# A hybrid decoder layer on one core: the samples' choice of blocks moved from the start of the prompt's attention to its end

**Profile.** How to read it: one execution, slowest core, us unless ns; L and a number is a source line. 1 busy time by engine, 2 the same in 40 slices (tenths; PEclk the granted TensorE clock), 3 DMA queues, 4 the chain that set the end, 5 groups by cost and what they waited for, 6 DMA issues and landing times.

```text
span 2744.4 us, 52460 instructions
## 1 busy us (share of the span) xinstructions
PE 2609.6 (95%) x20033; PEld 2483.7 (90%) x20033; DVE 2006.3 (73%) x3170; ACT 1084.5 (40%) x1369; POOL 52.1 (2%) x106
## 2 busy tenths in 40 slices
PE   8999999997888989997999999999899999999996
PEld 8999999995555569986999999999899999999995
DVE  4788732326864455689888888888788888888897
ACT  3111111115864452455555555555433333333334
POOL 0000000000001100000000000000000000000000
PEclk9999999998999999997999999999999999999998
DMA  8776643316025647653555555555886556655532
GB/s 250 234 233 207 191 83 77 82 43 234 2 93 208 229 127 213 195 149 129 197 193 188 187 191 184 182 182 182 288 297 187 186 179 190 195 178 185 185 109 69
DMA packets 511167, 474.30 MB, mean 173 GB/s; under 512 B 49276, under 2 KB 461140, under 8 KB 500278
## 3 DMA queue, kind: packets, MB, share of 16 engines
q1 hardware_dynamic: 505818, 405.80, 47.2%
q0 software_dynamic: 4608, 67.11, 6.4%
q10 hardware_dynamic: 652, 0.18, 0.0%
HBM read 384.48 MB, written 96.80 MB: 175 GB/s over the span
## 4 chain that ended last, share of the span: by engine, by line
PE 62%; DVE 6%; DMA 3%; issue 2%; ACT 2%; SPq 1%; DVEq 0%; ACTq 0%; POOL 0%; POOLq 0%
PE ps L2368 47%; PE ps L2297 7%; DMA sg<-in_cache_slc,idx 2%; PE ps L2245 1%; PE ps L2145 1%; PE ps L2135 1%; DMA w_s<-in_w_mlp 1%; PE ps L2197 1%; DVE pS L1437 1%; DVE w_sl L1592 1%; PE ps L2210 1%; PE ps L2223 1%; PE ps L2159 1%; SPq L536 1%; ACT pT L863 0%
## 5 line engine op out<-in xcount | busy, mean ns | idle before, releaser
L997 ACT ACTIVATE w_sh<-w_s 128x1024 fp32r<-128x1024 f32 (+1 forms) x512 | 473.2, 948 | 788.5 <-PE ps L2368 514.8
L2368 PE MATMUL ps<-f_b,w_sh 128*128 128x288 f32 x3584 | 714.3, 295 | 13.3 <-DVE y_t L1841 7.6
L1592 DVE TENSOR_TENSOR w_sl<-w_s,w_sh 128x1024 fp32r<-128x1024 f32 (+1 forms) x512 | 554.6, 1089 | 123.3 <-ACT w_sh L997 122.9
L2368 PEld LDWEIGHTS ps<-f_b,w_sh 128*128 128x128 f32 x3584 | 574.4, 189 | 16.2 <-issue 15.5
L2368 PE MATMUL ps<-f_b,w_sl 128*128 128x288 f32 x1792 | 527.0, 294 | 0.0
L2368 PE MATMUL ps<-h_u,w_sh 128*128 128x288 f32 x2560 | 516.2, 296 | 10.9 <-DVE h_u L1731 10.6
L2368 PEld LDWEIGHTS ps<-h_u,w_sh 128*128 128x128 f32 x2560 | 413.0, 190 | 12.3 <-issue 7.0
L2368 PE MATMUL ps<-h_u,w_sl 128*128 128x288 f32 x1280 | 377.9, 295 | 0.0
L754 ACT ACTIVATE w_hi<-w_raw 128x2048 fp32r<-128x2048 f32 x77 | 147.7, 1919 | 556.9 <-PE ps L1993 467.2
L2368 PEld LDWEIGHTS ps<-f_b,w_sl 128*128 128x128 f32 x1792 | 338.9, 189 | 0.0
L1993 PE MATMUL ps<-x_hi,w_hi 128*128 128x288 f32 x1440 | 310.6, 297 | 1.5 <-DVE x_lo L1141 1.5
(11 more groups left out here) (285 smaller groups left out, 3097.8 us busy)
## 6 DMA issues: line engine op xcount, KB each, us to landing
w_s<-in_w_mlp SPq DMA_DIRECT2D x512, 256.0 KB, 3.8
f_scratch<-f_st SPq DMA_DIRECT2D x32, 2016.0 KB, 8.8
f_b<-f_scratch SPq DMA_DIRECT2D x56, 1152.0 KB, 8.2
w_raw<-in_w_in SPq DMA_DIRECT2D x90, 512.0 KB, 5.1
w_raw<-in_w_out SPq DMA_DIRECT2D x128, 128.0 KB, 2.9
w_raw<-in_w_out SPq DMA_DIRECT2D x32, 512.0 KB, 4.3
x_r<-x_scratch SPq DMA_DIRECT2D x32, 288.0 KB, 4.3
wb<-in_cache_win SPq DMA_DIRECT2D x8, 1024.0 KB, 7.1
```

Source lines behind the costliest of these rows:

```text
L997: nc.scalar.activation(w_sh[m][:, :, :], blocks, ACT.Copy).then_inc(z_h[m], 1)
L1592: nc.vector.tensor_tensor(w_sl[m][:, :, :], blocks, w_sh[m][:, :, :].bitcast(F32), ALU.subtract).then_inc(z_l[m], 1)
L2368: last = nc.tensor.matmul(ps[:, bank, 0:TH], w[b][:, at_, cols], acts(k, x), start=(start and n == 0), stop=(stop and n == 2), skip_group_ ...
```

**Starting point.**

| what | value |
|---|---|
| median of 3 runs | 2745.22 us |
| lowest and highest run | 2739.02 and 2748.52 us |
| the profiled execution's own time | 2746.16 us |
| its span | 2744.4 us |
| mean granted TensorE clock | 0.979 |
| busy share of the span | TensorE 95%, VectorE 73%, ScalarE 40%, GpSimd 2% |
| chain that ended last, by engine | TensorE 62%, VectorE 6%, DMA 3%, ScalarE 2% |

**Task.**

```python
s_c = jnp.einsum('bqgrd,bngd->bgrqn', q, k_cmp) * scale
p_c = masked_softmax(s_c, cmask)
o_cmp = jnp.einsum('bgrqn,bngd->bqgrd', p_c.astype(v_cmp.dtype), v_cmp)
imp = jnp.sum(p_c, axis=2)
score = jnp.where(forced, FORCED_SCORE, jnp.where(cand, imp, -FORCED_SCORE))
_, sel = lax.top_k(score, n_sel)              # n_sel = 16; 8 blocks in a prompt, 33 in a sample
...
return gates[..., 0:1] * o_cmp + gates[..., 1:2] * o_sel + gates[..., 2:3] * o_win
...
mix = jnp.einsum('bte,ed->btd', jnp.concatenate([attn, conv_out], axis=-1), w_out)
```

**Patch.** The selection on VectorE is cut into five steps, called at the end of the prompt's attention: three before the last addition to the mix and two behind it. `s_b` 8 now says that the importance has been copied out of bank 6, and `s_b` 9 that the samples' output is in `mix`. The samples' compressed output stands in banks 4 to 7 in place of 2 to 5, and the last compressed output of the prompt in bank 2 in place of 7. ScalarE scales the first two queries among its copies, without waiting for `s_b`. TensorE waits for `s_a` 12 before the first score products, and for `s_b` 9 only behind them. Four small tiles get other places in SBUF.

```diff
-        vals = at("vals", X0 + 24960, [P, NB, 40])
+        vals = at("vals", W0 + 38912, [P, NB, 40])
...
-        m8 = at("m8", X0 + 27648, [P, NB, 8])
-        m5 = at("m5", X0 + 27904, [P, NB, 8])
-        pcts = at("pcts", X0 + 26368, [P, 2, P])
+        m8 = at("m8", W0 + 40192, [P, NB, 8])
+        m5 = at("m5", W0 + 40448, [P, NB, 8])
+        pcts = at("pcts", X0 + 18176, [P, 2, P])
...
+            act.wait_ge(s_one, 7)
+            cmp_out(0, 1, 4)
+            p_q(0, 0)
             act.wait_ge(s_one, 10)
-            for r in range(R):
-                cmp_out(r, 1, (4, 0, 1, 7)[r])
+            for r in range(1, R):
+                cmp_out(r, 1, (4, 0, 1, 2)[r])
+            p_q(1, 0)
...
             act.sem_inc(s_pe, 1)
-            act.wait_ge(s_b, 8)
-            p_q(0, 0)
-            p_q(1, 0)
             p_exp(0, 0)
...
-            dc(nc.vector.tensor_copy(vals[:, :, 1:NBLK - 1], ps[:, 6, 0:NB * NBLK].rearrange("p (b n) -> p b n", b=NB)[:, :, 1:NBLK - 1]))
-            dc.wait()
+            nc.vector.tensor_copy(vals[:, :, 1:NBLK - 1],
+                                  ps[:, 6, 0:NB * NBLK].rearrange("p (b n) -> p b n", b=NB)[:, :, 1:NBLK - 1]).then_inc(s_b, 1)
...
-            each(lambda b, row: nc.vector.max(m8[:, b, :], row))
-            each(lambda b, row: nc.vector.match_replace(row, m8[:, b, :], row, -2.0))
-            each(lambda b, row: nc.vector.max(m5[:, b, :], row))
...
+            def select(step):
+
+                if step == 0:
+                    dve.wait_ge(s_b, 8)
+                    each(lambda b, row: nc.vector.max(m8[:, b, :], row))
+                elif step == 1:
+                    each(lambda b, row: nc.vector.match_replace(row, m8[:, b, :], row, -2.0))
+                elif step == 2:
+                    each(lambda b, row: nc.vector.max(m5[:, b, :], row))
+                    dc(nc.vector.memset(m5[:, :, NSEL - FORCED - 8:8], -1.0))
+                    dc.wait()
+                elif step == 3:
+                    each(lambda b, row: nc.vector.match_replace(row, m5[:, b, :], row, -2.0))
+                else:
+                    dc(nc.vector.tensor_scalar(mb[:, :, :], vals[:, :, 0:NBLK], -1.5, NEG, ALU.is_gt, ALU.mult))
+                    dc.wait()
+                    dc(nc.vector.memset(mb[:, :, 0:1], 0.0))
+                    dc(nc.vector.memset(mb[:, :, NBLK - 1:NBLK], 0.0))
+                    dc.wait()
...
-                            ps[half, 2:6, x:x + 32].rearrange("p j (r t) -> p j r t", r=R)))
+                            ps[half, 4:8, x:x + 32].rearrange("p j (r t) -> p j r t", r=R)))
...
                 p_dve(r, r == R - 1)
+            select(0)
+            select(1)
+            select(2)
             p_out(1, R - 1)
+            select(3)
+            select(4)
...
-            pe.wait_ge(s_a, 5)
+            pe.wait_ge(s_a, 6)
             for r in range(1, R):
-                last = cmp_pv(r, 1, (4, 0, 1, 7)[r])
+                last = cmp_pv(r, 1, (4, 0, 1, 2)[r])
             last.then_inc(s_one, 1)
             pe.wait_ge(s_a, 9)
+            pe.wait_ge(s_b, 8)
...
-                        last = nc.tensor.matmul(ps[:, 2 + j, (2 * c + a) * HD:(2 * c + a + 1) * HD], vcs[rows, c, a, :],
+                        last = nc.tensor.matmul(ps[:, 4 + j, (2 * c + a) * HD:(2 * c + a + 1) * HD], vcs[rows, c, a, :],
...
-            pe.wait_ge(s_b, 8)
             for first in (t_qk, t_pv, t_pt):
                 pe.sem_inc(first, 12)
...
+            pe.wait_ge(s_a, 12)
             p_qk(0, 0)
+            pe.wait_ge(s_b, 9)
             for r in range(R):
                 p_pe(r, r == R - 1)
```

More of the change, by code:

```diff
@@ L834, in cmp_out, with p_q @@
                 nc.scalar.activation(mix[:, 2 * r + a, 0:TP], ps[:, bank, :], ACT.Copy).then_inc(s_a, 1)
+            def p_q(a, r):
+                nc.scalar.activation(pq[a][:, :], q_t[:, bass.ds(r, 1), a, 0:TP].rearrange("p r t -> p (r t)"), ACT.Copy, scale=SCALE).then_inc(s_q, 1)
             act.wait_ge(s_one, 6)
@@ L852, in p_exp @@
                 last.then_inc(s_ex, 1)
-            def p_q(a, r):
-                nc.scalar.activation(pq[a][:, :], q_t[:, bass.ds(r, 1), a, 0:TP].rearrange("p r t -> p (r t)"), ACT.Copy, scale=SCALE).then_inc(s_q, 1)
             def p_act(r, last):
```

**Outcome.** Run time stayed within half a per cent, down by 0.2%.

The kernel took 2739.57 us after the change (median of 20 runs, 2732.7 to 2744.41) against 2744.72 us before (20 runs, 2739.02 to 2750.47). The ratio is 0.998 with a 95% interval of 0.9973 to 0.9986, so 3.8 to 7.4 us faster. The profiled execution took 2743.12 us with a span of 2741.4 us. Single executions of one kernel differ by 11 to 12 us, so the few microseconds of this change are read from stretches of the traces and not from spans. The "first score" is VectorE's first reading of the prompt's scores out of PSUM.

The account below looks back on a forecast made before the run. Some 10 us before the prompt's attention were taken as bound by a chain through VectorE, not by transfers or a full engine. 5.1 + 1.5 - 0.2 = 6.4 us off 2745.2 gave 2738.8 us, range 2732.5 to 2745.

Parts of the forecast that it names:

- two terms of the sum: Around the start of the prompt's attention: 5.1 us won at the first score, and 1.5 us for TensorE's clock.
- The selection's share: Before the prompt's attention: 5.3 us of selection leave VectorE's chain, while the samples' product still ends near 641.9.
- the first failed step: Before the first score: query scaling and first score products run beside the copies to the mix; first score 5.1 us sooner.
- the second failed step: TensorE before the first score products: with an idle gap near 1 us the clock may stay up; 1.5 us at even odds.
- the price of 3 us: Start of the prompt's attention: the most that TensorE's clock staying up was said to win, before even odds.
- The end of the prompt's attention: Selection goes into VectorE's idle 3.44 and 2.66 us; three steps nearly fill the first gap, last addition some 0.2 us late.

**Why the prediction was right on the time, and where two of its steps missed.**

In this part the "first score" is VectorE's first reading of the prompt's scores, and the "samples' product" is TensorE's product for the samples' compressed output, which VectorE copies to the mix. Times of the chain count from VectorE's copy of the importance out of PSUM.

**The main cause.** The kernel became 3.8 to 7.4 us faster because VectorE's choice of the samples' blocks no longer stands between the samples' compressed product and the prompt's first score. The trace shows 4.15 us less from the copy of the importance to the first score (9.97 to 5.82 us) and 4.59 us less from that copy to the last addition to the mix (164.32 to 159.73 us). The prediction said 2738.8 us, and the median was 2739.57 us. That nearness is in part luck: single executions differ by 11 to 12 us, and two terms of the sum were too large.

**The selection's share.** The prediction took 5.3 us of selection out of the chain but started the copies only at the end of the samples' product. That was right: with the selection moved alone the copies waited 2.57 us for that product, the first score came 2.95 us sooner, and the kernel was 1.1 to 6.3 us faster. With everything but the move it gained 0.53 us at the first score, and the timed ratio was 1.0 (0.9989 to 1.0011). Together the parts give 4.15 us, more than the sum of 3.48 us. The change also has ScalarE copy bank 4 without waiting for TensorE's later products, which starts the samples' product at 1.28 us in place of 1.71 us behind the copy of the importance. With the selection still in the chain nothing waits for that. A further part is that, with the selection left in its place, the copies to the mix ended 7.91 us behind the copy of the importance against 7.62 us before: one step of the mask took 0.45 us in place of 0.29 us, and the copies then waited for the mask's last two writes.

**The overlap that did not come, the first failed step.** The prediction let "the first score products run beside" the copies to the mix, "since banks 0 to 3 wait only for ScalarE's copies", and so had the first score 5.1 us sooner. It was 4.15 us. The first score products also wait for `s_mx` 2, which VectorE raises with an increment that stands behind the copies in its own order: they started at 641.92 us, 0.3 us after the copies ended, and the trace named VectorE's queue as what released them. With only that increment put ahead of the copies, the first score came 1.16 us sooner and the last addition 1.04 us sooner. So the forecast left out a wait of up to 1.2 us, 0.5 us of which is that the first products ran at the low clock in the changed kernel (1.22 us against 0.72 us). In the other direction it left out the samples' product that came 0.4 us earlier.

**The clock, the second failed step, a mis-sized term.** The prediction gave 1.5 us, at even odds of a clock that stays up for 3 us behind a gap near 1 us. The gap was 2.19 us before the first score products, with 1.08 us behind them, and the clock fell: it stood at 0.50 from 643 to 646 (1.2 GHz). The low clock did not last as long as before (two windows of 3 us at 0.50 and one at 0.57, against five from 647 to 662), but the eight products of 512 columns fell into it either way and took 3.78 us against 3.79 us. From first score to last addition the kernel took 153.91 us against 154.35 us, so the term was 0.44 us, no more than this stretch varies by (153.63 to 154.96 us in the seven traces whose clock fell).

The short gap alone would not have saved it. With VectorE's increment put ahead of the copies, TensorE idled only 0.86 us before the first score products, but then 1.77 us behind them, the clock fell there, and the stretch took 154.03 us. With the gaps filled by five unread products the clock stayed at 1.00 and the stretch took 150.91 us, 3.00 us less than after the change; 1.79 us of it is in the eight products of 512 columns (1.99 us against 3.78 us). So the price of 3 us agrees with the one trace that shows it, and what was wrong was that a short gap would earn it. The Trainium skill, page "TensorE: Matmul & The Clock Gate", section "What's actually happening", says that the throttled state is the default and that activity releases it. The filled kernel agrees with it: the same chain with more activity in TensorE ran at full clock.

**The end of the prompt's attention.** The prediction charged 0.2 us for a selection that nearly fills the first gap. In the trace the last product ahead of the addition (its end is at 796.92 us) and the last of the three selection steps (796.95 us) ended together: from the second-last addition to the last it is 11.89 us, against 11.82 us before and 11.82 us with no selection at all, so 0.07 us. The mask was first read 3.92 us behind the addition in place of 3.35 us, 0.6 us that the prediction did not have, but TensorE waited for a gather at 14.70 us behind the addition's start (14.81 us before). With no selection at all the last addition came no sooner (160.06 us behind the copy of the importance, against 159.73 us).

**What the sum left.** The forecast's steps came to 6.4 us, and the trace has 4.15 + 0.44 = 4.59 us at the last addition, the cost at the end included. The timed difference agrees with either. In the profiled executions the samples' stage (from that addition to the first product of the output projection) was 4.0 us longer after the change (201.24 against 197.21 us), so that the spans differ by only 3.0 us. Over eight kernels it varied from 194.61 to 202.85 us, the longest being one without any selection. With one trace of each kernel its cause stays open. TensorE waited 9.3 us for gathers before and 7.2 us after, which speaks against the gathers. The granted clock goes with the time: between 800 and 1000 us its mean was 0.96 before and 0.92 after, the four kernels at 0.91 to 0.93 took 199.30 to 202.85 us for the stage, and the four at 0.94 to 0.96 took 194.61 to 197.21 us. Whether the low clock makes the stage long or comes of it no run tested.

**What to carry to other kernels.**

Work that nobody needs soon costs only the part that outlasts the next wait: here 5.3 us of selection were worth 2.95 us, since the product that VectorE then waited for ended 2.4 us into it. When an engine is to start ahead of another's work, list every semaphore it waits for, with the place of each increment in the order of the engine that gives it, initial increments too. And a shortened gap in TensorE is not yet a clock that stays up: ask which gap opens behind it, price the clock apart, and test it by filling the gaps.

**What the runs showed of the hardware.**

In two kernels TensorE idled 2.19 us before eight products of 128 columns and 1.08 us behind them. With the change the eight products already ran at the low clock (1.22 us), with the selection left out they still ran at the full one (0.71 us), and in both the clock was low for the products behind them. With gaps of 0.86 and 1.77 us it fell as well. With five unread products in the gaps it stayed at 1.00 through three windows of 3 us in which TensorE was busy 2.82, 1.26 and 2.08 us. In the changed kernel without them TensorE was busy 1.92 and 2.63 us in the first two of these windows, at 0.50 and 0.57.

The eight products of 512 columns took 3.78 us at the low clock and 1.99 us at the full one, and the first eight of 128 columns 1.22 and 0.71 us. From the first score to the last addition the clock that stayed up was worth 3.00 us, in one trace.
